# Asking for layer two's weights in quarters, between GpSimd's operations

**Profiler page.** One profiled execution on the slowest core, in us unless ns is written; L12 is line 12 of the kernel. 1 busy time (PEld: TensorE's weight loads), 2 busy tenths in 40 slices (PEclk: granted clock), 3 DMA queues, 4 the chain that ended last, 5 costly groups with the idle time before them and its releaser, 6 DMA issues.

```text
span 2141.8 us, 52033 instructions; the slowest of 8 cores (2119.6 to 2141.8 us)
## 1 busy us (share of the span) xinstructions
PE 2004.7 (94%) x18472; PEld 970.7 (45%) x18472; DVE 1317.1 (61%) x2372; ACT 1073.7 (50%) x2279; POOL 839.3 (39%) x1272
## 2 busy tenths in 40 slices
PE   5799999998889999999879999999999999999984
PEld 2344444444444444444434444444444444444442
DVE  2466665667556666666744676666666676666674
ACT  1454554555355545545534555455455554555552
POOL 1243443445324434434523344344334433443343
PEclk9899999999999999999989999999999999999996
DMA  9945445554634554457668444443444434344332
GB/s 165 195 139 140 128 127 145 141 137 137 144 101 136 143 146 122 134 140 177 147 141 183 139 120 121 120 109 122 120 131 130 118 116 126 111 124 126 113 120 65
DMA packets 160671, 283.74 MB, mean 132 GB/s; under 512 B 89184, under 2 KB 92000, under 8 KB 156576
## 3 DMA queue, kind: packets, MB, share of 16 engines
q1 hardware_dynamic: 142960, 229.26, 35.3%
q0 software_dynamic: 17456, 51.16, 14.7%
HBM read 140.40 MB, written 85.54 MB: 105 GB/s over the span
## 4 chain that ended last, share of the span: by engine, by line
PE 81%; DMA 6%; DVE 5%; issue 3%; ACT 2%; SPq 1%; POOL 1%; DVEq 0%; POOLq 0%; ACTq 0%
PE pb L364 45%; PE pb L466 21%; PE pb L376 9%; PE pb L401 6%; DMA cU<-cT 3%; DMA w_gb<-wb 1%; DMA Sb<-a2T 1%; ACT tmpa L618 1%; DVE cT L834 1%; DVE cT L836 1%; PE pb L415 1%; DMA w_ga<-wb 1%; DVE st6v L816 1%; DVE yT L709 1%; DVE xres L716 0%
## 5 line engine op out<-in xcount | busy, mean ns | idle before, releaser
L466 PE MATMUL pb<-w_o,yT 128*128 128x512 bf16 (+1 forms) x2080 | 473.2, 387 | 44.0 <-DVE yT L709 43.5
L730 DVE SCALAR_TENSOR_TENSOR xres<-xres,pb 128x512 f32<-128x512 f32 (+1 forms) x260 | 175.7, 685 | 320.6 <-PE pb L466 320.5
L466 PEld LDWEIGHTS pb<-w_o,yT 128*128 128x128 bf16 (+1 forms) x2080 | 204.7, 100 | 298.9 <-issue 70.0
L929 POOL TENSOR_TENSOR psc<-pst 128x2 f32<-128x2 f32 (+1 forms) x130 | 61.1, 470 | 642.7 <-ACT nt_a L532 642.7
L532 ACT ACTIVATE nt_a<-xres 128x512 bf16<-128x512 f32 (+1 forms) x260 | 164.8, 634 | 290.8 <-DVE xres L730 290.8
L964 POOL TENSOR_TENSOR tT<-tT,tmpa 128x512 f32<-128x512 f32 x128 | 172.2, 1372 | 267.0 <-ACT tmpa L618 267.0
L554 ACT ACTIVATE sgb<-pb 128x512 f32<-128x512 f32 x128 | 76.4, 597 | 387.4 <-PE pb L364 345.5
L364 PE MATMUL pb<-xT,w_bg 128*128 128x512 bf16 (+1 forms) x1088 | 232.4, 371 | 38.3 <-DMA w_bg<-wb 19.3
L760 DVE SCALAR_TENSOR_TENSOR a2T<-tmpa,pb 128x512 bf16<-128x512 f32 x128 | 88.4, 690 | 278.3 <-PE pb L364 277.5
L364 PE MATMUL pb<-xT,w_bv 128*128 128x512 bf16 (+1 forms) x1088 | 233.8, 373 | 11.3 <-DVE csq L844 8.7
L364 PE MATMUL pb<-xT,w_ga 128*128 128x512 bf16 (+1 forms) x1088 | 231.3, 371 | 8.1 <-ACT vn L596 5.4
(11 more groups left out here) (102 smaller groups left out, 2632.8 us busy)
## 6 DMA issues: line engine op xcount, KB each, us to landing
xres<-xp SPq DMA_DIRECT2D x64, 512.0 KB, 7.8
cU<-cT SPq DMA_DIRECT2D x128, 256.0 KB, 2.4
x1f<-xres SPq DMA_DIRECT2D x64, 512.0 KB, 2.9
xres<-x1f SPq DMA_DIRECT2D x64, 512.0 KB, 8.4
yp<-xres SPq DMA_DIRECT2D x64, 512.0 KB, 2.7
Sb<-a2T SPq DMA_DIRECT2D x272, 68.0 KB, 2.1
Sb<-Sb SPq DMA_DIRECT2D x68, 271.9 KB, 2.3
x1b<-xres POOLq DMA_DIRECT2D x64, 256.0 KB, 4.8
```

The lines of the kernel that those rows point to most:

```text
L466: ins = e.matmul(bank(key)[:un.pt, :], lhsT=yT[:, k, 128 * j:128 * j + un.pt], rhs=W["o0" if n2 == 0 else "o1"][:, k, :], start=(k == 0), ...
L730: e.scalar_tensor_tensor(out=xres[j][:PT, 512 * n2:512 * n2 + 512], in0=xres[j][:PT, 512 * n2:512 * n2 + 512], scalar=ALPHA, in1=bank(key) ...
```

**Old kernel.**

- median of 3 runs: 2145.93 us (2141.17 to 2147.9)
- span of the profiled execution, slowest core: 2141.8 us
- spans of its 8 cores: 2119.6 to 2141.8 us
- PE busy: 2004.7 us (94%)
- DVE, ACT, POOL busy: 61%, 50%, 39%
- DMA cU<-cT, issue to landing, median of the run: 2.4 us
- share of PE in the chain that ended last: 81%

**Computes.**

```python
DEPTH, D_MODEL, W_A, W_B, CONV_K = 2, 1024, 512, 512, 31
def layer(x, conv_hist, w_in, ..., w_out, post_ln_g, post_ln_b):
    h = jnp.einsum('bsd,de->bse', x, w_in)
    u, v, ga, bv, bg, gb = jnp.split(h, [...], axis=-1)      # six blocks of 512
    u = gelu(u); v = layer_norm(gelu(v), a_ln_g, a_ln_b)
    y_a = u * spatial_gating(v, a_ws, a_bias) * silu(ga)     # chunks of 128 positions
    a = bv * sigmoid(bg)
    c, new_hist = depthwise_causal_conv(conv_hist, a, b_conv_w, b_conv_b)
    y_b = silu(layer_norm(c, b_ln_g, b_ln_b)) * silu(gb)
    y = jnp.einsum('bse,ed->bsd', jnp.concatenate([y_a, y_b], axis=-1), w_out)
    return layer_norm(ALPHA * x + y, post_ln_g, post_ln_b), new_hist, v
# x_prompt (32, 2048, 1024), x_sample (16, 32, 1024): 4 and 2 sequences on each core
```

**Patch.** Each block of layer two is asked for with four transfers instead of one, each for two of the eight rows of 512 that a partition holds. The quarters of bg go out one behind the other at the start of unit 16. Those of bv go out one after each group of six small operations of the normalisation of unit 15's output. Those of gb are together, ahead of the variance step; those of v follow one by one the four products u * ga; those of u follow the four products that write yT; those of ga stand behind these. The eight quarters of o0 and o1 go out together in unit 17, right behind the normalisation of unit 16's output. The numbers that TensorE waits for on the weights' semaphores follow. Layer one's loads stay whole.

```diff
--- before.py
+++ after.py
@@ -352,7 +352,7 @@
         def pe_in_block(e, un, kind):
             x = xT[un.n % 2]
             if un.n == LU:
-                e.wait_ge(s_w[kind], 16 if kind == "bg" else 32)
+                e.wait_ge(s_w[kind], 64 if kind == "bg" else 80)
             elif un.n == 0 and kind != "bg":
                 e.wait_ge(s_w[kind], 16)
             for m in range(4):
@@ -368,7 +368,7 @@
         def pe_v(e, un):
             x = xT[un.n % 2]
             if un.n % LU == 0:
-                e.wait_ge(s_w["v"], 16 * (un.layer + 1))
+                e.wait_ge(s_w["v"], 16 + 64 * un.layer)
             for j in range(un.nj):
                 key = (un.n, "v", j)
                 pe_free(e, key)
@@ -454,8 +454,8 @@
 
         def pe_out(e, un, js):
             if un.n % LU == 0:
-                e.wait_ge(s_w["o0"], 16 * (un.layer + 1))
-                e.wait_ge(s_w["o1"], 16 * (un.layer + 1))
+                e.wait_ge(s_w["o0"], 16 + 64 * un.layer)
+                e.wait_ge(s_w["o1"], 16 + 64 * un.layer)
             e.wait_ge(s_ya, 4 * un.n + 4)
             e.wait_ge(s_yb, 4 * un.n + 4)
             for j in js:
@@ -890,12 +890,14 @@
             dve_out(e, units[-1])
 
 
-        def pool_weight(e, l, b):
-            if l:
-                last = {"o0": ("out", 2 * units[LU - 1].nj - 2), "o1": ("out", 2 * units[LU - 1].nj - 1),
-                        "v": ("v", units[LU - 1].nj - 1)}.get(b, (b, 3))
+        def pool_weight(e, b):
+            e.dma_start(out=W[b][:], in_=wb[0, WNAMES.index(b)]).then_inc(s_w[b], 16)
+
+        def pool_weight1(e, b, k):
+            if k == 0:
+                last = {"o0": ("out", 6), "o1": ("out", 7)}.get(b, (b, 3))
                 e.wait_ge(s_grp, pb.full((LU - 1,) + last))
-            e.dma_start(out=W[b][:], in_=wb[l, WNAMES.index(b)]).then_inc(s_w[b], 16)
+            e.dma_start(out=W[b][:, 2 * k:2 * k + 2, :], in_=wb[1, WNAMES.index(b)][:, 2 * k:2 * k + 2, :]).then_inc(s_w[b], 16)
 
         def pool_xT(e, n):
             un = units[n]
@@ -920,7 +922,7 @@
             else:
                 e.tensor_copy(out=a2seg(un)[:, :, 0, 0:15], in_=a2seg(un)[:, :, 0, TT // 2:TT // 2 + 15]).then_inc(s_hist, 1)
 
-        def pool_out(e, un):
+        def pool_out(e, un, between=()):
             n, PT = un.n, un.pt
             for j in range(un.nj):
                 c0 = 5 * (J[n] + j)
@@ -940,6 +942,8 @@
                                 op=ALU.subtract).then_inc(s_pc, 1)
                 e.wait_ge(s_pc, c0 + 5)
                 e.tensor_tensor(out=prs[:PT, j:j + 1], in0=psc[:PT, j, 3:4], in1=mhalf[:PT, 0:1], op=ALU.pow).then_inc(s_ps, 1)
+                for b in between:
+                    pool_weight1(e, b, j)
             if un.layer == 0:
                 for j in range(un.nj):
                     e.wait_ge(s_xo, J[n] + j + 1)
@@ -958,17 +962,21 @@
             e.wait_ge(s_veps, n + 1)
             e.tensor_tensor(out=sm1[:PT, 0:nj], in0=sm0[:PT, 0:nj], in1=mhalf[:PT, 0:nj], op=ALU.pow).then_inc(s_vrs, 1)
 
-        def pool_um(e, un):
+        def pool_um(e, un, between=()):
             for m in range(4):
                 e.wait_ge(s_ev["A"], pb.empty((un.n, "ga", m)))
                 e.tensor_tensor(out=b_u(un, m), in0=b_u(un, m), in1=b_ga(un, m), op=ALU.mult).then_inc(s_um, 1)
-
-        def pool_ya(e, un):
+                for b in between:
+                    pool_weight1(e, b, m)
+
+        def pool_ya(e, un, between=()):
             n, T = un.n, un.T
             for m in range(4):
                 e.wait_ge(s_ev["D"], pb.empty((n, "sgu", m)))
                 e.wait_ge(s_um, 4 * n + m + 1)
                 e.tensor_tensor(out=yT[:, m, 0:T], in0=b_sgu(un, m), in1=b_u(un, m), op=ALU.mult).then_inc(s_ya, 1)
+                for b in between:
+                    pool_weight1(e, b, m)
 
         def pool_program(e):
             src = xsT if units[0].sample else xpT[units[0].tile]
@@ -977,13 +985,13 @@
             for h in range(2):
                 e.dma_start(out=W["bg"][:, :, 256 * h:256 * h + 256],
                             in_=wb[0, 0][:, :, 256 * h:256 * h + 256]).then_inc(s_w0[h], 16)
-            pool_weight(e, 0, "bv")
+            pool_weight(e, "bv")
             e.dma_start(out=onesb[:], in_=c_par).then_inc(s_ones, 16)
             e.memset(mhalf[:], -0.5).then_inc(s_mh, 1)
             pool_hist(e, units[0])
-            pool_weight(e, 0, "gb")
-            pool_weight(e, 0, "v")
-            pool_weight(e, 0, "u")
+            pool_weight(e, "gb")
+            pool_weight(e, "v")
+            pool_weight(e, "u")
             for l in range(DEPTH):
                 e.dma_start(out=WmT[l][:], in_=a_wsT[l]).then_inc(s_wm, 16)
             e.wait_ge(s_mh, 1)
@@ -992,20 +1000,24 @@
                 if n == 0:
                     for h in range(2):
                         e.wait_ge(s_sb[h], SB[1])
-                    pool_weight(e, 0, "ga")
+                    pool_weight(e, "ga")
                 if n + 1 < LU:
                     pool_xT(e, n + 1)
                 if n == 0:
-                    pool_weight(e, 0, "o0")
-                    pool_weight(e, 0, "o1")
-                if n == LU - 1:
-                    pool_weight(e, 1, "bg")
-                    pool_weight(e, 1, "bv")
+                    pool_weight(e, "o0")
+                    pool_weight(e, "o1")
                 if un.sample:
                     pool_vrstd(e, un)
                     pool_um(e, un)
+                if n == LU - 1:
+                    for k in range(4):
+                        pool_weight1(e, "bg", k)
                 if n:
-                    pool_out(e, units[n - 1])
+                    pool_out(e, units[n - 1], ("bv",) if n == LU - 1 else ())
+                if n == LU:
+                    for k in range(4):
+                        pool_weight1(e, "o0", k)
+                        pool_weight1(e, "o1", k)
                 if n + 1 < NU:
                     if un.last:
                         e.wait_ge(s_ev["D"], pb.empty((n, "bv", 3)))
@@ -1018,19 +1030,16 @@
                     ns = len(un.segs)
                     e.tensor_scalar(out=alast[:, :, 0:ns, :], in0=alast[:, :, 0:ns, :], scalar1=0.5, scalar2=None,
                                     op0=ALU.mult).then_inc(s_al, 1)
+                if not un.sample:
+                    if n == LU - 1:
+                        for k in range(4):
+                            pool_weight1(e, "gb", k)
+                    pool_vrstd(e, un)
+                    pool_um(e, un, ("v",) if n == LU - 1 else ())
+                pool_ya(e, un, ("u",) if n == LU - 1 else ())
                 if n == LU - 1:
-                    pool_weight(e, 1, "gb")
-                if n == LU:
-                    pool_weight(e, 1, "o0")
-                    pool_weight(e, 1, "o1")
-                if not un.sample:
-                    pool_vrstd(e, un)
-                    if n == LU - 1:
-                        pool_weight(e, 1, "v")
-                        pool_weight(e, 1, "u")
-                        pool_weight(e, 1, "ga")
-                    pool_um(e, un)
-                pool_ya(e, un)
+                    for k in range(4):
+                        pool_weight1(e, "ga", k)
             pool_out(e, units[-1])
```

**Estimate beforehand.** TensorE was taken to bound the kernel, leaving only its gaps at the layer seam: 3.4, 12.4 and about 4 us won make 20 us, from 2146 to 2126 us, range 2112 to 2143 us.

**After the run.** The kernel needs nearly the same time, 0.29% more.

| | before | changed |
|---|---|---|
| median of 20 runs each | 2143.69 us | 2150.71 us |
| ratio of the changed kernel to the one before | | 1.0029, 95% interval 1.0015 to 1.0043 |
| spans of the 8 cores in the profiled execution | 2119.6 to 2141.8 us | 2128.5 to 2148.0 us |
| mean of the 8 spans | 2133.4 us | 2137.6 us |

The kernel became slower by 0.29%. Executions in which a whole die (in the last two experiments, cores 0 to 3) had a lower clock are left out of every ratio and mean. One figure given ahead of the prediction is wrong: 69.2 us is the length of the tile at the seam (989.32 to 1058.51 us); a tile away from it takes about 61.3 us, as unit 16 does now (990.64 to 1051.97 us).

What follows compares the result with a forecast made beforehand.

Steps and rivals of the forecast that it cites:

- The first gap: TensorE's idling at the seam for the shuffled convolution rows, 3.44 us, was to go: 3.4 us won.
- The turned-over convolution result cU gets through early: On SyncE's queue, cU needs 25.6 us behind the conv rows; 2 KB packets and later v, u, ga let it through.
- The wait ahead of the output product: Second gap, ahead of tile 16's output product: 18.4 us with its clock goes, less 6 us, giving 12.4 us.
- The wait moves to the convolution: In SyncE's queue the next tile's shuffle follows the transpose, which holds it 27.87 us; 6 us allowed as loss.
- The strongest way to the other side: No faster: same DMA work, transpose and shuffle end unchanged, v, u or ga slightly late; 2145 us; chance of same 0.15.
- The base of the sum: TensorE's losses at the seam on one core: 23.6 us of idling and 5.4 us of clock, 29 us in all.
- The third gap: Ahead of tile 17's output product, 4.62 us idle, 7.1 us with its clock: about 4 us was to go.
- The eight requests of the output weights: On GpSimd, they were to delay the variance step by some 3 us, mostly hidden.

Runs made afterwards that it cites:

- the last two experiments: Changed kernel with u and ga asked for early: 2133.6 us; all quarters at old places except u and ga late: 2143.1 us; kernel before: 2136.7 us (cores 0 to 3).

**Why the prediction was wrong.**

Forecast were 2126 us from 2146 us, 20 us won, within 2112 to 2143 us. Measured were 2150.71 us against 2143.69 us, a ratio of 1.0029 (1.0015 to 1.0043). The main cause: on some of the eight cores, four in the profiled execution, the requests for the weight blocks u and ga, which the change made later, fall into the time in which the transpose of the next input is already moving. The transpose then holds SyncE's queue for 38.0 to 43.0 us, where it was 22.2 to 28.1 us, and lands 7 to 13 us later still. The shuffle for the convolution, behind it in the same queue, comes so late that TensorE waits 21.6 to 26.8 us. The slowest core makes the time, and these four had spans of 2139.3 to 2148.0 us, the other four 2128.5 to 2135.4 us. The step of the prediction that failed is the wait for the convolution, put at 6 us; the gain ahead of the output product was put too high as well.

- *The first gap, the wait for the convolution's shuffled rows in the last tile of layer one, goes: 3.4 us.* Right, and worth more. The new moments, bv's above all, took the mean length of that tile over eight cores from 67.0 to 61.4 us; with all quarters at the old moments it was 65.4 us.
- *The turned-over convolution result cU gets through early, since packets are smaller and v, u and ga come later.* Right in kind: it landed after 9.6 to 18.8 us on the eight cores, where it was 20.8 to 27.6 us. The small packets are enough: at the old moments it landed after 9.8 to 15.2 us. The new moments with 8 KB packets helped on four cores (13.2 to 14.2 us) and hardly on the others (20.4 to 25.5 us). The Trainium skill, "DMA: Bandwidth & Descriptors", section "Queues, rings and completion order", has each DMA engine take turns between queues packet by packet; by that rule, smaller packets on GpSimd's queue favour SyncE's, and the traces agree with the 9.8 to 15.2 us.
- *The wait ahead of the output product, 18.4 us with its clock, goes whole.* Too much: the wait went from 15.51 to 9.84 us on the slowest cores, and the clock was still lost there (9.70 us for a product of 7.07 us). So 12.5 of the 18.4 us stayed. On the four cores that were not slow the wait was still 5.8 to 8.9 us: this term was put too high everywhere.
- *The wait moves to the convolution, because the transpose stands ahead of its shuffle: 6 us.* The mechanism was right and this term was mis-sized; it is the step that failed. The wait was 5.4 to 6.9 us on four cores, as forecast, and 21.6 to 26.8 us on the other four. What the prediction took for the length of the transpose, a hold of 27.87 us, was mostly waiting: in the kernel before its first packet moved 16.8 to 21.6 us after the issue, with all weights gone, and the rest took 5 to 9 us. Let through early, it moved among the weights instead, and nothing in the prediction priced that. With the shuffle put ahead of the transpose alone it was at most 0.3 us and the kernel took 2123.56 us (0.9936 of the kernel before): the whole loss and more stood in that place of the queue.
- *The strongest way to the other side: the DMA work is the same, the transpose and the shuffle end where they did, 2145 us.* The new size alone gives that outcome: with all quarters at the old moments the waits only changed place and the ratio was 0.9999. It missed that a transpose can end later than before: it moved 117 packets in a microsecond beside a thin stream of weights and 751 without one. Held back until the weights had landed, it took 3.8 to 6.1 us of the queue and landed by 1097.4 us, where it landed at 1103.6 to 1110.1 us on the slow cores of the changed kernel; no core waited over 10.7 us for the shuffle (ratio 1.0000).
- *The base of the sum.* It was read from one core of one execution, which waited 23.6 us at the seam for cU and the shuffled rows; the mean of its eight cores was 16.9 us. So even the cores that went as forecast won little: their three tiles took 204.6 us on the mean, against 207.8 us for the mean of all before. On the slow cores they took 221.5 us.
- *The third gap, ahead of the next tile's output product: 4 us of 7.1.* Right in kind: that tile's mean fell from 64.6 to 62.7 us.
- *The eight requests of the output weights cost GpSimd some 3 us, mostly hidden.* Right: they took 4.3 us against 1.1 us for the two before, and the wait ahead of that output product was at most 1.1 us.

What tells the cause from its rivals. Small packets at the old moments: 0.9999, no slow core, so it is not the size. Large packets at the new moments: 1.0176, four slow cores, so small packets are not needed for it; whether they soften it is not shown, since these quarters also differed in the partitions that they write. With u and ga alone asked for early again, and the rest as in the changed kernel, no core held the queue over 29.5 us; with quarters throughout but only these two late, six of eight held it for 32.9 to 37.6 us. The weights' bytes left at the transpose's first packet differ too, so this rival is weakened and not excluded: 1.7 to 1.9 MB in the first of these two kernels, 2.1 to 2.4 MB on the slow cores of the second, 2.0 to 2.2 MB with all quarters at the old moments, where no core held over 30.6 us. By amount it falls short: 0.5 MB more on the slow cores of the changed kernel would be some 2 us at 225 GB/s, an estimate from the rate measured just before, and the hold was some 11 us longer. Nor does an early start of the transpose: in that kernel it began 6.5 us after its issue on one core and held the queue for 24.9 us. In 48 cores of six kernels each one that was slow within its kernel had moved 23 to 527 packets of the transpose before the last request for ga, and each other one 12 at most.

Left open: why a request that comes while the transpose moves slows it for tens of microseconds. It isn't enough by itself: the transpose one tile earlier, at 997 us, met the four requests for bg at 1000.83 us and landed after 10.9 us; there nothing had been asked for on GpSimd's queue since 978 us. And why some cores start their transpose at 6 to 7 us and others at 12 to 13 us after its issue, in one execution of one program, wasn't tried; on the first kind cU landed after 9.6 to 15.3 us, on the others after 16.4 to 18.8 us.

**What to carry to other kernels.**

Before spreading requests out in time, look at what they will then run beside: a transfer made of thousands of small packets, here the transpose, is the one that suffers, and in a queue that works in order everything behind it suffers too. Put what an engine waits for next (the shuffle) ahead of what is needed a tile later (the transpose): in the changed kernel that one exchange in the order turned a loss of 0.29% into a gain of 0.64% over the kernel before. The exchange without the spreading was not run; in the kernel before, TensorE waited at most 0.4 us for that shuffle, and cU was what it waited for. A time for which a transfer holds its queue is not its length: look at its first packet before taking it as a bound. On eight cores, read the seam on all of them, since a change that splits them in two kinds is judged by the worse kind.

**What the runs showed of the hardware that was not expected.**

- A transpose of 1 MB (4096 packets of 256 bytes) held its queue for 3.8 to 6.1 us with the weights landed (5.9 to 8.2 us to landing), 24.9 to 30.6 us among weights asked for ahead of it, 32.9 to 43.0 us when requests of 2 KB packets came while it moved, and 50.7 to 66.5 us when these were of 8 KB packets.
- In the kernel before, behind 8 KB packets, the transpose held the queue for 22.2 to 28.1 us and moved in the last 5 to 9 us alone.
- Cores of one program and one execution fell into two kinds, parted in the changed kernel by the moment of the first packet (6.2 to 7.0 us or 12.3 to 13.3 us after the issue).
- After the 25.64 us wait the convolution took 3.61 us instead of 1.94 us. The granted clock was 0.50, the lower of its two levels (1.2 GHz), from 1095 to 1115 us, and the engine had done nothing since 1092 us.
